# Two attentions: the block transposes take a diagonal of reciprocal sums in place of the identity, and the pass that scaled the probabilities goes

**Profile.** The page is one execution under the profiler, slowest core; times in us unless marked ns, Lnnn a source line. Parts: engine busy times, 40 slices in busy tenths (PEclk is TensorE's granted clock), DMA queues, the critical chain, the costliest instruction groups (busy, mean ns, idle before and its releaser), DMA issues.

```text
span 2586.5 us, 32804 instructions
## 1 busy us (share of the span) xinstructions
PE 2510.2 (97%) x12818; PEld 2103.8 (81%) x12818; DVE 1618.7 (63%) x2541; ACT 1217.1 (47%) x1856; POOL 1135.5 (44%) x759
## 2 busy tenths in 40 slices
PE   5999999999999999999999999999999999999998
PEld 3788898877888888878788888888888888888886
DVE  7564998487555656675833366666776777754343
ACT  4343888344444443332533345544666666642132
POOL 0322544428787773444487334224332223325233
PEclk9999999999999999999999999999999999999999
DMA  6134001322221226553333322212111111157442
GB/s 274 66 108 145 1 1 66 114 79 93 90 82 74 90 102 238 185 175 106 109 109 119 122 74 80 92 66 98 58 50 63 61 58 50 58 208 272 150 183 98
DMA packets 84458, 275.81 MB, mean 107 GB/s; under 512 B 9392, under 2 KB 9520, under 8 KB 84304
## 3 DMA queue, kind: packets, MB, share of 16 engines
q1 hardware_dynamic: 84304, 273.71, 29.9%
HBM read 219.54 MB, written 54.13 MB: 106 GB/s over the span
## 4 chain that ended last, share of the span: by engine, by line
PE 77%; DVE 11%; ACT 5%; DMA 2%; issue 2%; POOL 1%; SPq 1%; DVEq 0%; ACTq 0%; POOLq 0%
PE ps L614 11%; PE ps L616 11%; PE ps L615 11%; PE ps L985 7%; PE ps L987 7%; PE ps L986 7%; PE ps L848 5%; PE ps L825 4%; PE ps L1042 2%; PE ps L806 2%; PE ps L807 2%; DVE wf L3055 2%; PE ps L1044 2%; PE ps L1043 2%; DVE wr L2397 1%
## 5 line engine op out<-in xcount | busy, mean ns | idle before, releaser
L3386 POOL TENSOR_TENSOR hl<-raw,hl 128x1024 fp32r<-128x1024 f32 x161 | 405.4, 2520 | 919.9 <-ACT hl L1401 919.7
L614 PE MATMUL ps<-ht,hl 128*128 128x512 f32 x1552 | 627.7, 404 | 16.6 <-DVE ht L2446 9.5
L616 PE MATMUL ps<-ht,hl 128*128 128x512 f32 x1552 | 608.3, 392 | 0.0
L615 PE MATMUL ps<-ht,hl 128*128 128x512 f32 x1552 | 607.4, 391 | 0.0
L614 PEld LDWEIGHTS ps<-ht,hl 128*128 128x128 f32 x1552 | 293.2, 189 | 78.1 <-DVE ht L2446 9.6
L616 PEld LDWEIGHTS ps<-ht,hl 128*128 128x128 f32 x1552 | 292.6, 189 | 63.8
L615 PEld LDWEIGHTS ps<-ht,hl 128*128 128x128 f32 x1552 | 293.3, 189 | 55.9 <-issue 1.4
L3462 POOL TENSOR_SCALAR wf<-wf,st 128x1024 f32<-128x1024 f32 (+1 forms) x192 | 168.9, 879 | 315.7 <-DVE st L2586 315.6
L1401 ACT ACTIVATE hl<-raw 128x1024 fp32r<-128x1024 f32 x163 | 171.5, 1054 | 176.1 <-PE ps L1044 67.0
L2386 DVE TENSOR_TENSOR ps<-ps,wf 128x512 f32<-128x512 f32 x116 | 80.8, 697 | 152.1 <-PE ps L987 151.9
L2600 DVE TENSOR_TENSOR wr<-ps,wr 128x512 fp32r<-128x512 f32 x192 | 101.0, 554 | 89.8 <-ACT wr L1657 87.3
(11 more groups left out here) (286 smaller groups left out, 5313.0 us busy)
## 6 DMA issues: line engine op xcount, KB each, us to landing
raw<-in_wst SPq DMA_DIRECT2D x243, 512.0 KB, 3.5
wf<-scratch_rows SPq DMA_DIRECT2D x32, 512.0 KB, 5.4
scratch_g<-wf SPq DMA_DIRECT2D x22, 512.0 KB, 2.6
wf<-scratch_g SPq DMA_DIRECT2D x44, 256.0 KB, 4.3
wf<-in_xT SPq DMA_DIRECT2D x16, 512.0 KB, 7.6
htf<-in_wst SPq DMA_DIRECT2D x16, 512.0 KB, 15.4
scratch_ys<-wr SPq DMA_DIRECT2D x16, 512.0 KB, 4.6
ht<-scratch_ys SPq DMA_DIRECT2D x32, 256.0 KB, 5.8
```

What stands on the lines that cost most here:

```text
L614: self.op.matmul(out, wh, xh[:, c], start=(j == 0), stop=False)
L615: self.op.matmul(out, wh, xl[:, c], start=False, stop=False)
L616: t = self.op.matmul(out, wl, xh[:, c], start=False, stop=(j == kt - 1))
L3386: self.op.tensor_tensor(K.hl[:, u * 2048 + 1024:u * 2048 + 2048], K.raw[:, i % 3 * 1024:(i % 3 + 1) * 1024], hi.bitcast(F32), ALU.subtract ...
```

**Timings so far.**

- median of 3 runs: 2589.08 us (2588.21 to 2592.17)
- span of the profiled execution: 2586.5 us
- TensorE matmul busy: 2510.2 us, 97% of the span
- VectorE, ScalarE, GpSimd busy: 1618.7, 1217.1, 1135.5 us
- chain that ended last: TensorE's share: 77%
- of it line 848, line 825: 5%, 4%
- GpSimd at line 3462: 192 instructions, 168.9 us, mean 879 ns
- first attention, about 261 to 440 us: TensorE 175.55 of 179 us busy
- second attention, about 1800 to 2308 us: TensorE 502.84 of 508 us busy

**Reference program.**

```python
# first block, per 128 queries, all 1024 keys
s = jnp.einsum('bqkgd,bskd->bkgqs', qi, k) * scale
p = jax.nn.softmax(s, axis=-1)
o = jnp.einsum('bkgqs,bskd->bqkgd', p, v)
# second block, per 128 queries, keys up to the block's last query
s = jnp.einsum('bhqd,bhkd->bhqk', q[:, :, q0:q1], k[:, :, :q1]) * scale
s = s + fcum[:, :, q0:q1, None] - fcum[:, :, None, :q1]
s = jnp.where(kpos[None, :] <= qpos[:, None], s, -jnp.inf)
o = jnp.einsum('bhqk,bhkd->bhqd', jax.nn.softmax(s, axis=-1), v[:, :, :q1])
```

**Change tried.**

`weigh` no longer multiplies the row of probabilities. GpSimd multiplies the 128x128 identity by the reciprocal sums, one per partition, and writes this diagonal into one of four 128-column parts of `bsb`. That tile held the biases that line 2521 adds in the token mixing, so the first attention waits for those four reads. TensorE then makes the turned block as a plain matmul of the unscaled probabilities (loaded as weights) with the diagonal, where it was a transpose against the identity. All operands stay float32.

```diff
+    def diag(self, g):
+        return self.bsb[:, 128 * (g % 4):128 * (g % 4) + 128]
+
...
-                t = self.op.transpose(K.ps[2][:, o:o + 128], K.w(p)[:, j * 128:(j + 1) * 128],
-                                      K.c_id)
+                t = self.op.matmul(K.ps[2][:, o:o + 128], K.w(p)[:, j * 128:(j + 1) * 128],
+                                   K.diag(g), start=True, stop=True)
...
-    def weigh(self, A, g, qt, p, causal):
-
-        K = self.K
-        nk = (qt + 1) * 128 if causal else 1024
+    def weigh(self, A, g):
+
+        K = self.K
         rd = K.st[:, 4 * (g % 16) + 2:4 * (g % 16) + 3]
-        pw = K.w(p)[:, 0:nk]
+        if A == 1:
+            for m in range(4):
+                self.wait_ge(*K.at("zbias", m))
         self.wait_ge(*K.at("rd", A, g))
-        self.op.tensor_scalar(pw, pw, rd, 0.0, ALU.mult,
+        self.op.tensor_scalar(K.diag(g), K.c_id, rd, 0.0, ALU.mult,
                               ALU.add).then_inc(*self.done("weighed", A, g))
...
-                self.weigh(1, s + 2, (s + 2) % 8, 18 + (s + 2) % 4, False)
+                self.weigh(1, s + 2)
...
-                    self.weigh(2, g + 2, 7 - (s + 2) % 8, 9 + (g + 2) % 3, True)
+                    self.weigh(2, g + 2)
```

**Predicted.** TensorE was taken to bound both attentions, so GpSimd's savings count for little. The sum was 2589 + 124 for doubled records - 3 for less waiting = 2710 us, 8 times in 10 between 2698 and 2722 us.

**Outcome.** New time over old: 1.0454, so slower.

The changed kernel takes 2707.79 us (median of 4 runs, 2707.18 to 2708.61) against 2590.16 us of the kernel before, which was run once more beside it. The ratio is 1.0454, 95% interval 1.0439 to 1.0468: 117.6 us slower. The profiled execution has a span of 2705.4 us.

A forecast was written before the change was run, and what follows sets the result against it.

The forecast's parts named there:

- the added wait for the bias reads: Start of the first attention: claimed to be long met by then, and given nothing.
- step from the records to the price: Block turns on TensorE: plain float32 call is two records, 0.223 us against 0.109 us; 0.114 us times 1088 blocks gives 124 us.
- step that nearly all of it comes out at the end: Both attentions: the chain runs on TensorE from step to step, so nearly all of the 124 us should reach the end.
- two effects that I had put at 10 us each for the range: Short second-attention groups paying less, 10 us missing; first load of a doubled matmul costing more in 192 steps, 10 us added.
- The 3 us that I gave back to the shorter GpSimd pass: TensorE's 4.3 us idle for the weighing at line 825: a 128-column diagonal is ready sooner, giving back 3 us.
- The way to the other side: Diagonal matmul issued as one record at 0.109 us: only 3 us of waiting go, about 2586 us; not-slower chances 0.02 and 0.03.

**Why the prediction was right.**

I forecast 2710 us (2698 to 2722), slower; the kernel took 2707.79 us, 117.6 us more than before.

**The main cause** is that turning a block by a plain float32 matmul is two TensorE instructions, each with its own weight load, where the transpose is one. The matmul records in the trace rose by 1088, from 12818 to 13906, one for each of the 1088 blocks, and TensorE's busy time rose by 123.3 us. The kernel became 117.6 us slower. With the transpose replaced by a plain float32 matmul against the constant identity, and nothing else changed, the kernel took 2707.31 us. With the transpose put back into the changed kernel, where the diagonals are still made but the division is left out, it took 2588.85 us against 2590.05 us before. That run also keeps the added wait for the bias reads, to which I had given nothing, and no cost of it shows.

**The step from the records to the price was right.** I read in the trace of before that another plain float32 matmul of the same shape (line 1202: 64 calls in the program, 128 records) has two records per call, and that its sixteen records move the chain on by 1.78 us, where eight transposes take 0.87 us. After the change the sixteen records of eight blocks took 1.79 us. The mean duration could not have shown this: it is 273 ns for a transpose and 275 ns for a record of the matmul. The Trainium skill's page "FP8 and Floating Point Precision", section "TensorE Precision Notes", says that a true float32 matmul is four passes through the array. A float32r matmul of 512 columns, four times 128, moves this chain on by 0.23 us, and a plain float32 block took 0.224 us, so the size would fit. It fits as well with two records at about the 0.109 us of a transpose; the trace shows two records, what happens inside one is not seen, and no run here tells the two readings apart.

**The step that nearly all of it comes out at the end was right.** TensorE was busy for 176.85 of 180.30 us from the first to the last turn of the first attention, and for 461.74 of 466.90 us of the second. The first grew by 54.3 us and the second by 65.2 us; 1088 blocks at 1.79 / 8 - 0.87 / 8 = 0.115 us would be 125 us. What is missing lies mostly in the first attention (512 x 0.115 = 58.9 us against 54.3). There TensorE's own idle time shrank from 3.45 to 1.46 us (length less busy time), and the waits of its weight loads for VectorE, 2.6 us, went. The two together have the size of what is missing; that both came out at the end in full is not shown. In the trace of before, the waits of the weight-load queue in the first attention (engine and line, what it waited for: us, times, longest):

```profile
PEld ps L825 <- POOL wf L3462: 3.6, 2, 3.2
PEld ps L848 <- DVE htf L2609: 2.3, 8, 0.4
PEld ps L806 <- ACT wf L1642: 0.8, 1, 0.8
PEld ps L848 <- DVE ht L2600: 0.3, 1, 0.3
```

After the change the only one left in that stretch with its releaser is this:

```profile
PEld ps L828 <- POOL bsb L3466: 1.9, 1, 1.9
```

Neither of the two effects that I had put at 10 us each for the range showed. Short groups of blocks in the second attention were to cost less, and the first load of a doubled matmul more; the second attention grew by 65.2 us, where 576 blocks at 0.115 us are 66.2 us, so at most the two cancelled.

**The 3 us that I gave back to the shorter GpSimd pass were the wrong step, though too small to matter.** I took it that TensorE's wait for the pass, 4.3 us before the turns, would mostly go. With transposes and the short pass, TensorE waited 1.6 us for GpSimd there, but now 2.9 us for VectorE where it had been 0.5 us: its idle time before the turns fell from 4.8 to 4.4 us, and the whole kernel gained 1.2 us (ratio 0.9991, 0.9981 to 1.0000). With the plain matmul the short pass was no gain at the end: against the identity, with the long pass, the kernel took 2707.31 us, with the change 2707.79 us. In the trace the first attention was 2.3 us longer with the long pass, and the stretch between the attentions 3.3 us shorter, in part at a higher granted clock.

What did come back is more than 3 us: 125 us by the price of a block against 117.6 us measured. Most of it does not need the short pass. With the long pass kept and each block transposed twice, the kernel took 111.8 us more, where 1088 records at 0.109 us are 118.6 us. That a slower TensorE lets the other engines catch up is my reading of this; no run tests it alone. So it is partly luck that the sum came within 2.2 us.

**The way to the other side failed at its condition.** I had named as the strongest one that the diagonal matmul is issued as one record at the transposes' price, for about 2586 us. The float32 matmul was issued as two. One record is what a plain matmul in float32r does: with probabilities and diagonals in that type the kernel took 2592.29 us, 0.1% over the kernel before (1.0000 to 1.0020). So the idea of turning by a diagonal need not cost TensorE anything; done in float32 it cost 117.6 us, and even without that cost it had about 1 us to win, since GpSimd was hardly what the attentions waited for.

**What to carry to other kernels.**

Before a transpose is turned into a matmul that does useful work on the way, count the records per call of a like matmul in the same trace: in float32 the plain matmul was two instructions per call, the transpose one, and the durations of single records (275 and 273 ns) hid it. Look too at what an engine will wait for next once a wait is shortened: here some 96 us less work on GpSimd, with the transposes kept, moved the end by about 1 us, as TensorE then waited for VectorE. On the other side, 0.11 us more per block on a busy TensorE came out nearly in full. If a block is to be scaled while it is turned, float32r does it in one record, at the price of rounding the probabilities to that type.

**What the runs showed of the hardware.**

A second transpose of the same 128x128 block cost 0.11 us, as much as the first; nothing was saved by having the same weights and columns again. A record of 128 columns with new weights took about the same in three forms: 0.109 us for a float32 transpose, 0.112 us for half of a plain float32 matmul, and 0.85 / 8 = 0.106 us in float32r, while 512 columns in float32r took 0.23 us, which would be 0.058 us for 128. So these short matmuls did not go by their columns alone.

Whether the weight load that each has sets their pace was not tried. One group in the trace of before bears on it: line 1216, plain float32 with two records per call, has 128 moving columns like the others but loads weights of 64 columns (the weight loads, then one stretch of the chain):

```profile
L1216 PEld LDWEIGHTS ps<-wf 128*64 128x64 f32 x256 | 13.8, 137 | 2.8 <-issue 2.8
```

```profile
1526.82 1.90 PE ps L1216 x32
```

That is 1.90 / 32 = 0.059 us a record, about half of the 0.112 us with 128 columns of weights. It points to the weight load, but does not settle it: these matmuls come in pairs that write different halves of the partitions, and may run side by side.

The Trainium skill's page "TensorE: Matmul & The Clock Gate", in its section "Terms", calls transpose mode four times faster for FP32. Here the transpose was 1.79 / 0.87 = 2.06 times as fast as the plain float32 matmul of a block, in streams in which each block loads its own weights.
